# A second home for raw gate and up weights, late sums along the free axis, and a twelve-slot ring for the down projection

## The diff under test

- There are two places for raw gate and up weights. Even chunks from 4 on use the second. The load of chunk f+2 is issued while chunk f is under way, as soon as chunk f's weights are split; chunk 3's waits for three of chunk 2's splits and its four mixes.
- Chunk 2's four weight mixes move from GpSimd to VectorE, and its plain weights are rounded and split ahead of the mixed ones.
- The late rows are laid out by the host so that each 128x1024 piece has one output column per partition and all inputs along the free axis. VectorE multiplies a piece by the row of silu(c) and sums it in the same instruction into one column. Three landing places take the place of two. The folds, their trips to memory and the product with ones for the first gate are gone; the gates are turned into rows through memory.
- The ring of the down projection has twelve slots. Three are filled when chunk 20 begins (f == FC - 2 in the loop of SyncE), six more after the last late piece, the others after the last product of chunk 21.

```diff
 EARLY = 2
 LATE = N_MOD - EARLY
-FOLDS = (64, 32, 16, 8, 4, 2, 1)
-GATES, COLUMNS = (3, 6), ((1, 2), (4, 5))
+GATES, SHIFTS, SCALES = slice(0, LATE, 3), slice(1, LATE, 3), slice(2, LATE, 3)
+N_GATES = len(range(0, LATE, 3))
+ADA_RING = 3
...
 PLAIN = ("b11", "b21", "b12", "b22")
-SLOT = {(0, "b11"): "b11", (0, "b12"): "t2", (0, "b21"): "b21", (0, "b22"): "t4",
-        (1, "b11"): "t3", (1, "b12"): "t1", (1, "b21"): "b22", (1, "b22"): "extra"}
+SLOT = {(0, "b11"): "b11", (0, "b12"): "b21", (0, "b21"): "t3", (0, "b22"): "t1",
+        (1, "b11"): "b22", (1, "b12"): "t2", (1, "b21"): "t4", (1, "b22"): "extra"}
+FIRST = ("b11", "b21", "b22", "t2", "t3", "t1", "t4")
 HALF_OF = {"b11": ("g", 0), "b12": ("u", 0), "b21": ("g", 1), "b22": ("u", 1)}
...
+def split_no(f, w):
+
+    return split_all(f - 1) + (FIRST if f == 2 else WEIGHTS).index(w) + 1
+
...
+
+def raw_place(f):
+
+    return int(f > 3 and f % 2 == 0)
+
+
+def raw_no(f):
+
+    return len([g for g in range(f + 1) if g != 1 and raw_place(g) == raw_place(f)])
 
 
...
+
+        if f == 2:
             sp.wait_ge(self.first_split, len(PLAIN))
+        elif f == 3:
+            sp.wait_ge(self.t_made, 4)
+            for w in ("b11", "b21", "b22"):
+                sp.wait_ge(self.split, split_no(2, w))
+        elif f == 4:
+            self.blended(sp)
         else:
-            sp.wait_ge(self.t_made, 4 * (f - 1))
-            sp.wait_ge(self.split, split_all(f))
+            self.raw_free(sp, f - 2)
         for k in "gu":
-            self.load_one(sp, f + 1, k)
+            self.load_one(sp, f, k)
+
+    def raw_free(self, sp, f):
+
+        sp.wait_ge(self.t_made, 4 * (f - 1))
+        sp.wait_ge(self.split, split_all(f))
...
         p, j = STEP[n]
         if n < 2:
-            sp.wait_ge(self.t_made, 4 * (FC - 2))
-            sp.wait_ge(self.split, split_all(FC - 1))
+            self.raw_free(sp, FC - 2)
+        elif SLOTS_AHEAD - 2 <= n < SLOTS_AHEAD:
+            self.raw_free(sp, FC - 1)
         elif slot_no(n) >= SLOTS:
             self.slot_vacant(sp, slot_no(n) - SLOTS)
...
-        self.fill(sp, n)
+        if n >= SLOTS_AHEAD:
+            self.fill(sp, n)
 
     def fill_pair(self, sp, j):
...
+    ffn = SplitFfn(nc, s, "ffn1", w_gu, wd, h_dram, extra, other_raw, ByChunks())
+    ffn.x_sb, ffn.gate, ffn.h_raw, ffn.gate_count, ffn.grown_by = x_sb, gate, h_raw, 16, TT
+    first_raw, second_raw = ([raw[k][:, :, :].rearrange("p c n -> p (c n)") for k in "gu"] for raw in ffn.raw)
+    ffn.slots = second_raw + [h_raw[:, :, :].rearrange("p a n -> p (a n)"), silu_row[:, :]]
+    ffn.slots += [ada[:, m, :] for m in range(ADA_RING)] + first_raw
+    ffn.slots += [ffn.spare[:, :], ffn.gain_rows[:, :], ffn.offset_rows[:, :]]
...
-        ffn.load_next(sp, 1)
+        ffn.load(sp, 2)
+        sp.wait_ge(silu_ready, 1)
+        sp.dma_start(silu_dram, silu_rows[0:1, :]).then_inc(rows_sent, 16)
         sp.dma_start(table[:, :, :], rope_table.rearrange("(i p) d -> p i d", p=P)).then_inc(table_in, 16)
         sp.wait_ge(table_in, 16)
         for f in range(1, FC):
-            if 1 < f < FC - 1:
-                ffn.load_next(sp, f)
             ffn.store_hidden(sp, f - 1)
-            if f <= LATE:
-                sp.wait_ge(zeroed, f)
-                sp.dma_start(part_late[0:1, f - 1, :], b_src[:, EARLY + f - 1, :]).then_inc(bias_in[f - 1], 16)
+            if f + 2 < FC:
+                ffn.load(sp, f + 2)
+            if f == FC - 2:
+                for n in range(LAG):
+                    ffn.fill(sp, n)
         sp.wait_ge(weighed, count)
-        for n in range(LAG):
+        for n in range(LAG, SLOTS_AHEAD):
             ffn.fill(sp, n)
+        send_gates()
         sp.wait_ge(ffn.made, made_all(FC - 1))
         for n in range(LAG, STEPS):
             ffn.fill_ahead(sp, n)
-            if n == LAG + 4:
+            if n == SLOTS_AHEAD + 1:
                 ffn.store_hidden(sp, FC - 1)
             if BACK_FROM <= n < BACK_FROM + TT:
                 i = n - BACK_FROM
                 sp.wait_ge(ffn.d_split, cut_no(n - PACE))
                 sp.dma_start(x_sb[:, i, :], x_src[:, i, :]).then_inc(ffn.x_back[i], 16)
...
-        sp.wait_ge(folded, 16 * len(FOLDS))
-        for at, (first, _) in enumerate(COLUMNS):
-            sp.dma_start(cols_dram[at:at + 1, :, :], part_late[0:1, first:first + 2, :]).then_inc(cols_sent, 16)
-        sp.wait_ge(cols_sent, 32)
-        with nc.allow_non_contiguous_dma(reason="four rows of 4 KB, turned into columns"):
-            for m in range(2):
-                for v, place in enumerate((shifts, scales)):
-                    sp.dma_start(place[:, m + 1, :], cols_dram[m, v, :].rearrange("(c p) -> p c", p=P)).then_inc(cols_back, 16)
-        sp.wait_ge(gates_made, 2)
-        for v, at in enumerate(GATES):
-            sp.dma_start(gate_dram[v:v + 1, :], part_late[0:1, at, :]).then_inc(gate_out, 16)
-        sp.wait_ge(gate_out, 32)
-
...
         def bring(n):
             if n < count:
                 v, k = divmod(n, DC)
-                if n >= 2:
-                    pool.wait_ge(weighed, n - 1)
-                pool.dma_start(ada[:, n % 2, :], w_src[:, k, (EARLY + v) * D:(EARLY + v + 1) * D]).then_inc(ada_in[n % 2], 16)
+                if n >= ADA_RING:
+                    pool.wait_ge(weighed, n - ADA_RING + 1)
+                pool.dma_start(ada[:, n % ADA_RING, :], w_late[v, k]).then_inc(ada_in[n % ADA_RING], 16)
...
                            channel_multiplier=1).then_inc(filled, 1)
-        ffn.mix_weights(pool, 2)
         ffn.blended(pool)
-        pool.memset(part_late[:, 0, :], 0.0).then_inc(zeroed, 1)
-        bring(0)
+        pool.wait_ge(rows_sent, 16)
+        pool.dma_start(silu_row[:, :], silu_dram.to_broadcast([P, D])).then_inc(rows_in, 16)
+        pool.dma_start(late_bias[:, :, :], late_bias_cols.rearrange("p (v c) -> p v c", c=DC)).then_inc(bias_in, 16)
+        for n in range(ADA_RING):
+            bring(n)
         for f in range(2, FC):
             if f > 2:
                 ffn.hidden(pool, f - 1, 1)
-            if f == 2:
-                pool.wait_ge(ffn.made, made_all(1))
-            bring(1 if f == 2 else 3 * f - 7)
+                bring(3 * f - 6)
             if f + 1 < FC:
                 ffn.mix_weights(pool, f + 1)
             if f > 2:
-                bring(3 * f - 6)
                 bring(3 * f - 5)
-            if f <= LATE:
-                pool.memset(part_late[:, f - 1, :], 0.0).then_inc(zeroed, 1)
+                bring(3 * f - 4)
             ffn.hidden(pool, f, 0)
...
-        pool.wait_ge(weighed, count)
-        for n, rows in enumerate(FOLDS):
-            if n:
-                pool.wait_ge(folded, 16 * n)
-            pool.dma_start(part_late[0:rows, 1:LATE, :], part_late[rows:2 * rows, 1:LATE, :], accum_op=ALU.add,
-                           max_dma_last_dim=4096).then_inc(folded, 16)
-
...
-        for w in ("b11", "t2"):
+        for w in FIRST[:4]:
             ffn.round_weight(act, 2, w)
...
         ffn.plain_silu(act, 1, 0)
-        for w in WEIGHTS[4:]:
-            ffn.round_weight(act, 2, w)
+        ffn.round_weight(act, 2, "t4")
         ffn.plain_silu(act, 1, 1)
...
             else:
-                act.wait_ge(gate_summed, 1)
-                act.wait_ge(weighed, count - 1)
-                act.activation(gate[:, :], ffn.banks[:, 1:3, :].rearrange("p a n -> p (a n)"), ACT.Copy, scale=0.5,
-                               bias=0.5).then_inc(ffn.gate_in, 1)
                 ffn.round_step(act, 0)
...
-        act.wait_ge(folded, 16 * len(FOLDS))
-        for v, part in zip(GATES, (1.0, 0.5)):
-            act.activation(part_late[0:1, v, :], part_late[0:1, v, :], ACT.Copy, scale=part, bias=part).then_inc(gates_made, 1)
-        act.wait_ge(cols_back, 64)
-        for m in range(2):
-            act.activation(scales[:, m + 1, :], scales[:, m + 1, :], ACT.Identity, bias=ones[:, 0:1])
...
         def weigh(n):
             if n < count:
                 v, k = divmod(n, DC)
-                dve.wait_ge(ada_in[n % 2], 16 * (n // 2 + 1))
-                if k == 0:
-                    dve.wait_ge(bias_in[v], 16)
-                else:
-                    dve.wait_ge(weighed, n)
-                dve.scalar_tensor_tensor(out=part_late[:, v, :], in0=ada[:, n % 2, :], scalar=silu_c[:, k:k + 1],
-                                         in1=part_late[:, v, :], op0=ALU.mult, op1=ALU.add).then_inc(weighed, 1)
+                if n == 0:
+                    dve.wait_ge(rows_in, 16)
+                dve.wait_ge(ada_in[n % ADA_RING], 16 * (n // ADA_RING + 1))
+                w = ada[:, n % ADA_RING, :]
+                dve.scalar_tensor_tensor(out=w, in0=w, scalar=1.0, in1=silu_row[:, :], op0=ALU.mult, op1=ALU.mult,
+                                         accum_out=late_cols[:, v, k:k + 1]).then_inc(weighed, 1)
+
+        def late_columns():
+            dve.wait_ge(bias_in, 16)
+            dve.wait_ge(weighed, count)
```

(70 more changed lines are left out.)

59 lines of the change are left out of this document (25 added, 34 removed).

## What the kernel has to compute

```python
mod = jax.nn.silu(c) @ w_ada[l] + b_ada[l]
sh1, sc1, g1, sh2, sc2, g2, sh3, sc3, g3 = jnp.split(mod[:, None, :], N_MOD, axis=-1)
u = x * (1.0 + sc1) + sh1
x = layer_norm(ALPHA * x + 0.5 * (1.0 + g1) * swiglu(u, ffn1_wg[l], ffn1_wu[l], ffn1_wd[l]), ln_g[l, 0], ln_b[l, 0])
...
# swiglu(u, wg, wu, wd) = (silu(u @ wg) * (u @ wu)) @ wd
# D_MODEL = 1024, D_FF = 2816, SEQ = 1024, all float32; then the token mixer and a second feed-forward
```

## Baseline

| | before |
|---|---|
| median of 3 runs (lowest, highest) | 1135.58 us (1105.16, 1143.51) |
| the profiled execution: time, span of its slowest core | 1105.52 us, 1104.0 us |
| PE, PEld, DVE, ACT, POOL busy, share of the span | 93%, 75%, 72%, 46%, 31% |
| L677, products of the chunks, by form: t_hi, b_hi, t_lo, b_lo | 197.5, 152.0, 124.5, 95.0 us |
| L1290, late rows on VectorE, x56 | 95.3 us busy, 44.2 us idle before it, until a transfer into ada_rows |
| L568, rounding of raw weights on ScalarE, x40 | 25.1 us busy, 122.8 us idle before it, 115.3 us of them until a transfer into ffn_raw_g |
| transfers issued by GpSimd into ada_rows, x56 | 512.0 KB each, median 4.8 us to landing |
| HBM read, written | 168.34 MB, 12.61 MB |

### Profiler output for the unedited kernel

The page is one execution under the profiler, slowest core; times in us unless marked ns, Lnnn a source line. Parts: engine busy times, 40 slices in busy tenths (PEclk is TensorE's granted clock), DMA queues, the critical chain, the costliest instruction groups (busy, mean ns, idle before and its releaser), DMA issues. The chain is left out here.

```text
span 1104.0 us, 16789 instructions; the slowest of 8 cores (1082.8 to 1104.0 us)
## 1 busy us (share of the span) xinstructions
PE 1022.9 (93%) x4746; PEld 833.3 (75%) x4746; DVE 794.1 (72%) x1120; ACT 510.0 (46%) x886; POOL 342.9 (31%) x299
## 2 busy tenths in 40 slices
PE   4987899999999999989899899799999999979896
PEld 2766788888788888778788688699997557867685
DVE  4894677686777767667858778664735658889998
ACT  4562232232323223233456345553465546779694
POOL 0024475655556556310123010000000212524452
PEclk9998999999999999989999899899999999989899
DMA  8903545555454554477799962056231106399970
GB/s 256 324 20 96 182 137 162 169 156 188 150 168 141 164 180 153 152 217 235 215 293 272 262 184 60 16 144 225 83 115 54 40 1 229 119 321 296 326 255 20
DMA packets 91255, 187.10 MB, mean 169 GB/s; under 512 B 18563, under 2 KB 31251, under 8 KB 90140
## 3 DMA queue, kind: packets, MB, share of 16 engines
q1 hardware_dynamic: 78846, 147.78, 42.6%
q0 software_dynamic: 12320, 38.26, 12.3%
HBM read 168.34 MB, written 12.61 MB: 164 GB/s over the span
## 5 line engine op out<-in xcount | busy, mean ns | idle before, releaser
L677 PE MATMUL ffn_banks<-ffn1S_blends,ffn1A_t_hi 128*128 128x512 f32 x640 | 197.5, 390 | 0.0
L677 PE MATMUL ffn_banks<-ffn1S_blends,ffn1A_b_hi 128*128 128x512 f32 x480 | 152.0, 399 | 12.1 <-DVE ffn1A_u L728 12.0
L677 PEld LDWEIGHTS ffn_banks<-ffn1S_blends,ffn1A_t_hi 128*128 128x128 f32 x640 | 120.1, 188 | 25.5 <-issue 0.5
L1290 DVE SCALAR_TENSOR_TENSOR late_part_late<-ada_rows,far_silu_c,late_part_late 128x1024 f32<-128x1024 f32 x56 | 95.3, 1702 | 44.2 <-DMA ada_rows<-in_w_ada 44.2
L677 PE MATMUL ffn_banks<-ffn1S_blends,ffn1A_t_lo 128*128 128x512 f32 x320 | 124.5, 389 | 0.0
L677 PEld LDWEIGHTS ffn_banks<-ffn1S_blends,ffn1A_b_hi 128*128 128x128 f32 x480 | 91.7, 193 | 34.0 <-issue 14.8
L677 PE MATMUL ffn_banks<-ffn1S_blends,ffn1A_b_lo 128*128 128x512 f32 x240 | 95.0, 396 | 0.0
L568 ACT ACTIVATE ffn1A_t_hi<-ffn1A_t 128x512 fp32r<-128x512 f32 x80 | 48.3, 626 | 97.7 <-POOL ffn1A_t L555 84.3
L568 ACT ACTIVATE ffn1A_b_hi<-ffn_raw_g 128x512 fp32r<-128x512 f32 x40 | 25.1, 627 | 122.8 <-DMA ffn_raw_g<-in_ffn_gu 115.3
L585 DVE TENSOR_TENSOR ffn1A_t_lo<-ffn1A_t,ffn1A_t_hi 128x512 fp32r<-128x512 f32 x80 | 72.2, 925 | 8.8 <-ACT ffn1A_t_hi L568 8.8
L932 PE MATMUL ffn_banks<-ffn1B_d_hi 128*128 128x512 f32 x188 | 73.4, 390 | 3.7 <-ACT ffn1R_p L974 1.8
(11 more groups left out here) (464 smaller groups left out, 2598.8 us busy)
## 6 DMA issues: line engine op xcount, KB each, us to landing
ada_rows<-in_w_ada POOLq DMA_DIRECT2D x56, 512.0 KB, 4.8
ffn_raw_g<-in_ffn_gu SPq DMA_DIRECT2D x21, 512.0 KB, 6.6
ffn_raw_u<-in_ffn_gu SPq DMA_DIRECT2D x21, 512.0 KB, 7.6
ffn1E_early_room<-in_w_early SPq DMA_DIRECT2D x8, 1024.0 KB, 18.6
over_values_slot<-in_ffn_wg SPq DMA_DIRECT2D x3, 2048.0 KB, 11.4
hidden<-ffn1A_c SPq DMA_DIRECT2D x22, 256.0 KB, 8.5
hidden<-ffn1A_u SPq DMA_DIRECT2D x22, 256.0 KB, 6.4
ffn1R_pair<-hidden POOLq DMA_DIRECT2D x22, 256.0 KB, 7.8
```

What stands on the lines that cost most here:

```text
L677: last = pe.matmul(out, b[w][:, cols], u[a][:, c, :], start=(not joins and c == 0 and m == 0), stop=(c == KC - 1 and m == 2), skip_group_c ...
L1290: dve.scalar_tensor_tensor(out=part_late[:, v, :], in0=ada[:, n % 2, :], scalar=silu_c[:, k:k + 1], in1=part_late[:, v, :], op0=ALU.mult, ...
```

## Measured

The kernel now needs 1.5% less time.

The changed kernel takes 1089.37 us (median of 5 runs, lowest 1087.58) against 1106.83 us before (median of 5, lowest 1103.97). The ratio is 0.9845, with a 95% interval from 0.982 to 0.987: 1.5% or 17 us faster. In some executions of either kernel a few cores run at a lower granted clock and the time is longer; the ratio leaves these out, and since the profiled execution of the changed kernel is one of them (1109.16 us, cores 2 and 3 at 0.938), its stages are read from the other six cores, whose spans are 1072.6 to 1086.0 us. The first table is from the slowest core of each (core 1 before, core 3 after).

A forecast was written before the change was run, and what follows sets the result against it. TensorE was held full in the steady chunks, losing time only at the stage's beginning and at the change to the down projection. 6 + 4 + 1 - 2 = 9 us off 1105.5 gave 1096 us, between 1084 and 1109.

The forecast's parts named there:

- the slice from 80 to 100 us: Start of the first feed-forward's chunks: loading chunk 3's raw weight after three splits and the mixes returns about 6 of 7.3 us.
- the late rows: Beside a full TensorE in the chunks: three slots empty VectorE's waits, worth 0 to 2 us, counted as 1.
- VectorE's added work: At 60 to 80 us, VectorE, busy 18.55 us, gets four weight mixes and earlier splits: a cost of 2 us.
- The steady chunks: First feed-forward, steady chunks: TensorE is full, so faster transfers can bring nothing there.
- The stop at 485 us: Chunks to down projection: slot's weight is there, pair lands earlier without the slots' transfers; 4 of 6 us gained.

## Review

### Why the prediction was nearly right, and where it was not

The forecast was 1096 us, 9 us less than 1105.5, as 6 in the slice from 80 to 100 us, 4 where the chunks give way to the down projection, 1 for the late rows, and 2 back for VectorE's added work. The kernel takes 1089.4 us (ratio 0.9845, 0.982 to 0.987), 17 us less. The range and the direction held, and it stays within 2% as forecast; but of the four terms only the smallest has about its size, and that the total came near owes much to luck: a cost of 11 us that nobody saw stood against gains that were larger than forecast.

**The main cause of the measured outcome.** TensorE's stops among the chunks of the feed-forward are gone. Its 1680 matmuls of chunks 2 to 21 fill 381 us at the pace of the kernel before, and took 398.1 us there. 9 of these 17 us hung on one place in a queue: moving the load of chunk 3's raw weights ahead of the first late row's bias, in the kernel before and with nothing else, brought the chunks to 388.9 us and the kernel to 1101.3 us (ratio 0.9942, 0.9908 to 0.9977). In the changed kernel there is no such bias transfer. The other 8 us are slack for VectorE from two sources that stand in for each other. With one place for raw weights the chunks stayed at 392.3 us, with two landing places for late pieces at 393.0 us, against 392.2 us in the changed kernel, though VectorE waited 89 and 49 us again; with both undone, at the pace of before, they rose from 381.3 to 386.1 us. That is 5 of the 8 us; the other 3 us weren't traced to one part. Outside the chunks the opening gave 2.8 us and the down projection 5.0 us.

**What the prediction did not see.** 11 of the 17 us that the stops in the chunks had cost were given back at once: the changed kernel starts a matmul of the chunks every 0.2333 us, not every 0.2267 us, at the same granted clock of 1.00. The change drops a tile of 8 columns, and the blends behind it move by 32 bytes a partition. With an unused tile of that size in its place the chunks took 381.3 us and the kernel 1075.95 us (ratio 0.9706, 0.9663 to 0.9748). No other part of the change was found to cost as much.

**The steady chunks: held to be full, and they were not.** The prediction held: "In its steady chunks TensorE is full, and faster transfers can bring nothing there". In the kernel before TensorE waits for VectorE in the chunks for 10.7 us as the mean of the cores; 5.9 us of that is the one stop that ends at 96 to 99 us, and 4.8 us are short stops behind it. With one place for raw weights and two landing places for late pieces together, at the pace of before, the chunks took 4.8 us more, so the earlier and deeper transfers of the change do bring something there. The prediction gave that nothing beyond the 1 us for the late rows.

**The slice from 80 to 100 us: right place, wrong wait.** The prediction gave 6 us to it, because the raw weight "can't be loaded before all seven splits of chunk 2 are done". The splits were a condition, but not the one that came last, and this step failed. With the load put back behind all seven splits in the changed kernel, the chunks stayed at 392.3 us and the kernel at 1085.9 us. In the kernel before the load stood behind the bias in SyncE's queue, the bias waited for GpSimd's zeros at 85.75 to 86.7 us, and the load was issued at 87.18 us, though the last split had started at 81.88 us. So the stop did vanish, by about its 5.9 us, for another reason than the one given; that the size is right is luck. The waits of VectorE for ScalarE named the engines rightly; what ScalarE waited for had to be read from the queue that issues the load.

**The stop at 485 us: 4 us forecast, none measured.** On the six cores that are compared, the 23 us behind the last product of the chunks hold 81 matmuls as the mean, against 85 before, and the stop there is 3.3 us, against 2.5. The prediction had seen that the pair of operands for the first P7 step is still asked for only after the last product, but held that it would land earlier without the slots' transfers. This step failed: the blend of the pair started 6.7 us after the pair's issue, against 5.8 us before, with three more pairs asked for right behind it. With the six slots filled late again that time was 5.9 us, a second stop came, and the down projection took 217.8 us against 216.8, a difference within that between runs. The 5.0 us that the down projection did gain lie later: in the kernel before every core stops once to five times between 500 and 550 us, for 1.8 to 5.0 us (mean 3.4 us), and none of the six cores stops between 490 and 600 us after. Of the kernels with twelve slots, those with a part undone included, 62 cores were profiled without a lowered clock, and 61 of them do not stop in that stretch; of the 24 cores profiled with seven slots 22 do. The ring is the part of the change that bears on this place, but it was not undone alone, so that is argued and not shown.

**VectorE's added work: 2 us of cost forecast, 2.8 us of gain measured.** The prediction saw four weight mixes and earlier splits come to a VectorE that is busy 18.55 of 20 us. It left out what the mixes cost while they ran on GpSimd: two of VectorE's operations beside them took 1.53 and 1.50 us instead of 0.69. Moving only the mixes, in the kernel before, brought the last plain product from 75.1 to 71.4 us. This agrees with the Trainium skill, "SBUF — State Buffer", section "Who interferes with whom": a VectorE instruction with two inputs in SBUF contends with a GpSimd instruction that reads SBUF. Of the 3.7 us chunk 2's first matmul got 2.9 (from 75.4 to 72.5 us), and the kernel gained nothing that can be told (ratio 0.9993, 0.9968 to 1.0019), for the next stop, behind the bias, grew by 1.5 us. In the full change the last plain matmul comes at 70.5 us and chunk 2's first at 72.6 us, 2.8 us earlier than before; between the two TensorE waits 1.8 us for ScalarE's silu. The stop behind the bias is gone there, and the gain counts.

**The late rows: about right.** The three landing places took away 44 us of VectorE's waits on the slowest core. With two places instead, all else as changed, the chunks took 393.0 against 392.2 us: at most 0.8 us, inside the forecast of 0 to 2 us, and not more than the cores differ.

### What to carry to other kernels

Read a missing transfer from the queue that issues it: the instruction ahead of it may wait for something that neither the data nor the consumer needs, and here that was worth 9 us of a stage. After a change that adds or drops tiles compare the pace of undisturbed matmuls at the same granted clock, since a stage can lose every stop and still be slower. Two cures for one lack of slack must be undone together before either is called useless, and a gain upstream of a stop can be taken back by that stop until it is gone.

### What the runs showed of the hardware

Matmuls of 128x512 fp32r with a weight load each start every 0.2267 or every 0.2333 us over hundreds of microseconds, both at granted clock 1.00, and which of the two depends on where the tiles lie: 32 bytes a partition on the right side of SBUF moved the whole chunk stage from one to the other and back (443 matmuls in 100 us before, 430 in the changed kernel, 442 with 8 unused columns put back; 430 or 431 and 442 or 443 on every one of the eight cores of the last two). There the moving operand, the blends, lies on the right side and the weights on the left. In the down projection, where both operands of a matmul lie on the same side, the pace stayed (40 us hold 177 matmuls in the changed kernel and 178 with the columns). That it is the distance of the moving from the stationary operand that counts is a guess from this; other shifts were not tried.

For comparison, the Trainium skill, "TensorE: Matmul & The Clock Gate", section "Wait — 56ns, not 53.3ns?", measures 215.7 ns from start to start for back-to-back matmuls of 512 columns once warm; the traces here have 226.7 and 233.3 ns.
